# A two-layer trunk with 32 experts per layer, on one core: another order for its weight loads

## The chip, the cores and the metric

The kernel runs on one core of a Trainium2 chip. The metric is the device time of one launch in microseconds; for the kernel before, the median of three runs is 557.69 us.

The engines, as the views name them: PE multiplies matrices (PEld is its weight load, beside it), DVE, ACT and POOL do elementwise work, SP issues nearly all transfers.

## The reference

256 tokens of width 1024 go through two layers. Each is a mixer and a mixture of experts, both with a residual; all in fp32.

```python
for layer in range(2):
    h = rms_norm(x, mix_norm[layer])
    if layer == 0:   # A: window attention with sinks;  B: HGRN2 recurrence
        mix = concat(A(h @ w_in), B(h @ w_in)) @ w_out
    else:            # C: gated DeltaNet;  D: retention
        mix = concat(C(h @ w_in), D(h @ w_in)) @ w_out
    x = x + mix
    t = rms_norm(x, moe_norm[layer])
    # router: best of 4 groups, best 2 of its 8 experts, gate[token, group, expert]
    for grp in range(4):
        hid = silu(einsum('td,edf->tef', t, w_gate[grp])) * einsum('td,edf->tef', t, w_up[grp])
        out = out + einsum('tef,efd->td', hid * gate[:, grp, :, None], w_down[grp])
    x = x + out
```

An expert has gate and up weights of 1024 x 128 each and down weights of 128 x 1024: three loads of 512 KB. All 32 experts of a layer are computed, each for the tokens sent to it, up to 32 places an expert.

## The kernel before

**Products in fp32.** A projection's weights are split into a rounded high part and a rest, on ACT (`split_hi`, L697, WH) and DVE (`split_lo`, L716, WL); PE multiplies three times. The experts' weights are used as they are.

**Weights come through one queue.** SP issues every weight load in program order. A load that must wait for its place (a semaphore wait ahead of it) holds back all loads behind it. The places:

- RAW: four slots of 12 KB a partition. A slot holds a chunk of an in or out projection's weights (up to 384 columns), and later one expert's gate, up and down.
- XG and XD, over the split units WH and WL: four more experts' gate and up, and four more down weights.
- XTRA, XTRB, XTRC: gate and up of three more experts, in space of the mixer and the router.

So there are eleven places for gate and up (`GU_RING = 11`) and eight for down. The loads of experts 0 to 10 go out while the out projection still runs, in an order written out by hand (`experts_in`), each behind the wait that frees its place: a unit split (`unit_lo`, `unit_used`), outputs of a mixer (`b_O`, `c_R`), squares (`m_sq`), the router's logits (`m_lg`).

**The out projection's weights.** In layer 0 they come as three whole chunks in slots 1, 2 and 3 (`chunks_in`, L485). In layer 1 they come as twelve units (a unit is 256 rows of a chunk) through a ring of four places in slot 2 (`UNIT_SLOT`, `unit_in`, L495). ACT's squares of the residual rows (L1062) and the transposed copy HH (L1067) follow the last residual add (DVE, L1439), then the router.

**The experts' stage.** Experts go in eight quads of four. PE's loop over quads is: gather the tokens (L2248), gate and up of quad q + 1 (L2289), down of quad q (L2339), combine (L2361), so a quad's gate products stand ahead of the down products of the quad before it. The loads that reuse a place follow in this order on SP:

```python
for q in range(2, QUADS):
    gate_up_in(q)          # waits for the gate products of quad q - 2, then loads 4 experts' gate and up
    if q > 2:
        down_in(q - 1)     # waits for the down products of quad q - 3, then loads 4 down weights
last_down_in()             # quad 7's down weights, in two halves of 512 columns
```

`gate_up_in(q)` loads experts 4q + 3 to 4q + 6 (the ring has eleven places, so it stands three experts ahead of quad q); for q = 7 that is expert 31 alone. A further expert for tokens that don't fit (`spill_in`) comes between.

Of the kernel before, what the change touches and what calls it, by code (L numbers as in the profile page):

```python
# [17 lines left out]
F32 = mybir.dt.float32  # L18
# [6 lines left out]
P = 128  # L25
T = 256
# [90 lines left out]
def program(nc, x, mix_norm, moe_norm, ev_w_in, ev_w_out, a_q_gain, a_k_gain, a_sinks, b_lb_logits,  # L117
# [4 lines left out]
    with ctx:  # L122
# [137 lines left out]
        PTRS = m.take("PTRS", [P, T], F32R)  # L260
        YL = m.take("YL", [P, D], F32R)
# [113 lines left out]
        landed_value = [16 * sum(slot_at(e) == slot_at(i) for e in range(i + 1)) for i in range(len(plan))]  # L375


        UNIT_SLOT = 2
        UNIT_RING = 4

        def ring_no(i, j):

            return unit_no[i, j] - unit_no[slot_of[1, "out", OUT_UNITS[1][0][0]], OUT_UNITS[1][0][1]]

        def in_ring(i):
            return plan[i][:2] == (1, "out")

        def unit_landed(n):

            chunks = sum(slot_at(e) == n % UNIT_RING for e in range(slot_of[1, "out", 0]))  # L390
            return 16 * (chunks + n // UNIT_RING + 1)
# [22 lines left out]
        def downs(l, q):  # L414

            return (8 * QUADS + 2) * l + 8 * PLACE[q] + (8 if q < QUADS else 2) - (6 if PLACE[q] > PLACE[QUADS] else 0)
# [28 lines left out]
        def _(sp):  # L445
# [41 lines left out]
            def unit_in(n):  # L487

                c, j = OUT_UNITS[1][n]
                _, c0, w = OUT_CHUNKS[c]  # L490
                if n >= UNIT_RING:
                    cc, jj = OUT_UNITS[1][n - UNIT_RING]
                    sp.wait_ge(sem("unit_lo"), unit_no[slot_of[1, "out", cc], jj] + 1)
                o = 768 * (n % UNIT_RING)
                sp.dma_start(RAW[:, UNIT_SLOT, o:o + 2 * w].rearrange("p (k n) -> p k n", k=2),  # L495
                             w_out[1][0, 2 * j * P:2 * (j + 1) * P, c0:c0 + w].rearrange("(k p) n -> p k n", p=P)
                             ).then_inc(sem(f"landed{n % UNIT_RING}"), 16)

            def first_units_in():

                last_in = len(CHUNKS[1]) - 1
                sp.wait_ge(sem("unit_lo"), slot_units[slot_of[1, "in", last_in - 3]])
                for c in range(last_in - 3, last_in + 1):
                    i = slot_of[1, "in", c]
                    sp.wait_ge(sem(f"landed{slot_at(i)}"), landed_value[i])
                for n in range(UNIT_RING):
                    unit_in(n)

            def experts_in(l):
# [27 lines left out]
                def last_down_in():  # L537
# [3 lines left out]
                    for b in range(2):  # L541
                        cs = slice(512 * b, 512 * b + 512)
                        for j in range(4):
                            g, e = divmod(4 * q + j, E)
                            sp.dma_start(down_raw(q, j)[:, cs], moe_w_down[l, g, e][:, cs]).then_inc(sem(f"last_in{b}"), 16)
# [6 lines left out]
                def into_slot(j, m):  # L552

                    i = max(i for i in range(units_through[l] // 4) if slot_at(i) == j)
                    if plan[i][:2] == (l, "out"):
                        w = OUT_CHUNKS[plan[i][2]][2]
                        inside = [jj for jj in range(4) if 2 * jj * w < (m + 1) * D and 2 * (jj + 1) * w > m * D]
                        sp.wait_ge(sem("unit_lo"), max((unit_no[i, jj] + 1 for jj in inside), default=slot_units[before(i)]))
                    elif l == 0:
                        sp.wait_ge(sem("b_O"), 2)  # L560
                    else:
                        sp.wait_ge(sem("c_R"), 2)
                    load("gu_in" if m < 2 else "dn_in", 0, j, m)

                def chunk_free(c, j, ms=range(3)):
                    sp.wait_ge(sem("unit_lo"), slot_units[slot_of[1, "in", c]])
                    for m in ms:
                        load("gu_in" if m < 2 else "dn_in", 0, j, m)

                def ring_free(n, m):  # L570
                    c, j = OUT_UNITS[1][n]
                    sp.wait_ge(sem("unit_lo"), unit_no[slot_of[1, "out", c], j] + 1)
                    load("gu_in" if m < 2 else "dn_in", 0, UNIT_SLOT, m)

# [2281 lines left out]
```

## Time and profile before

| | us |
|---|---|
| median of three runs (lowest, highest) | 557.69 (553.71, 557.84) |
| the profiled execution | 560.13 |
| its span, mean granted clock of PE | 558.3, 0.971 |
| PE busy | 511.4 (92%) |
| DVE, ACT, POOL busy | 284.7, 246.4, 82.5 |

The span runs from the first to the last instruction of the execution; the rest of its time lies around it. The two layers follow each other: experts of layer 0 from about 148 to 246 us, of layer 1 from about 452 to 553. The page's slices show the DMA engines at their full share in both of these stretches and PE at 8 to 9 tenths.

### The profile page before, as it was taken

The numbers are of one execution on the slowest core, as the hardware profiler recorded it, in microseconds if no ns is written. First come the engines' busy times: TensorE is split into PE (matmuls) and PEld (weight loads), VectorE is DVE, ScalarE is ACT, GpSimd is POOL, SyncE is SP. The second block draws the span as 40 slices with busy tenths as digits, with TensorE's granted clock in tenths as the row PEclk, the third lists the DMA queues.
The fourth block names the chain that finished last, engine by engine and source line by source line (L and its number), as shares of the span: only waits on it lengthen the run. The fifth ranks groups of instructions, "written<-read, shape, count | busy, mean of one in ns | idle before, by whom it ended". The sixth has DMA issues, their size and how long they took to land.

```text
span 558.3 us, 11283 instructions
## 1 busy us (share of the span) xinstructions
PE 511.4 (92%) x4756; PEld 422.4 (76%) x4756; DVE 284.7 (51%) x536; ACT 246.4 (44%) x479; POOL 82.5 (15%) x101
## 2 busy tenths in 40 slices
PE   5999999999897988999999999999989889499985
PEld 5999999997663646549999999799988657155642
DVE  2669988756311211147899535687647721121113
ACT  5667578664342323146554734322437524123311
POOL 5814821100000000012000750011110000000000
PEclk9999999997998997999999999899999999789999
DMA  9992233679999999989554333000436999999992
GB/s 315 298 358 81 83 144 115 224 263 413 394 406 409 409 408 409 350 295 314 162 181 156 113 114 114 1 4 2 155 111 204 407 409 408 409 409 409 408 362 81
DMA packets 56996, 143.88 MB, mean 258 GB/s; under 512 B 4612, under 2 KB 29408, under 8 KB 56816
## 3 DMA queue, kind: packets, MB, share of 16 engines
q1 hardware_dynamic: 55792, 141.68, 67.9%
q0 software_dynamic: 976, 1.38, 1.0%
q8 instruction: 39, 0.64, 0.5%
q10 hardware_dynamic: 176, 0.07, 0.1%
q14 instruction: 13, 0.11, 0.1%
HBM read 142.07 MB, written 1.05 MB: 256 GB/s over the span
## 4 chain that ended last, share of the span: by engine, by line
PE 61%; DMA 13%; DVE 11%; ACT 6%; SPq 6%; issue 2%; ACTq 0%; DVEq 0%
DMA RAW<-moe_w_down 8%; PE PS L2289 7%; PE PS L720 6%; PE PS L722 6%; PE PS L721 6%; SPq L516 4%; PE PS L2248 3%; PE PS L756 3%; PE PS L757 3%; PE PS L758 3%; PE PS L2339 3%; DMA XD<-moe_w_down 3%; SPq L518 3%; DVE SL L1447 2%; PE PS L2456 2%
## 5 line engine op out<-in xcount | busy, mean ns | idle before, releaser
L720 PE MATMUL PS<-WH,HTH 128*128 128x384 f32 (+2 forms) x272 | 90.7, 333 | 4.1 <-DVE WL L716 2.1
L716 DVE TENSOR_TENSOR WL<-RAW,WH 128x768 fp32r<-128x768 f32 (+2 forms) x84 | 77.2, 955 | 23.3 <-ACT WH L697 23.0
L722 PE MATMUL PS<-WH,HTL 128*128 128x384 f32 (+2 forms) x272 | 87.6, 322 | 0.0
L721 PE MATMUL PS<-WL,HTH 128*128 128x384 f32 (+2 forms) x272 | 87.5, 322 | 0.0
L697 ACT ACTIVATE WH<-RAW 128x768 fp32r<-128x768 f32 (+2 forms) x84 | 63.1, 798 | 3.5 <-PE PS L722 2.1
L1447 DVE SCALAR_TENSOR_TENSOR HID<-SIL,MW,PS 128x128 f32<-128x128 f32 x18 | 6.3, 347 | 108.8 <-ACT SIL L1117 108.8
L720 PEld LDWEIGHTS PS<-WH,HTH 128*128 128x128 f32 x272 | 51.3, 189 | 5.6 <-issue 2.9
L721 PEld LDWEIGHTS PS<-WL,HTH 128*128 128x128 f32 x272 | 51.4, 189 | 0.0
L722 PEld LDWEIGHTS PS<-WH,HTL 128*128 128x128 f32 x272 | 51.3, 188 | 0.0
L1439 DVE TENSOR_TENSOR YL<-PS,YH 128x512 fp32r<-128x512 f32 (+1 forms) x34 | 23.5, 691 | 48.2 <-ACT YH L1133 40.8
L756 PE MATMUL PS<-HTH,WH 128*128 128x256 f32 x160 | 45.9, 287 | 0.4 <-DVE HTL L1447 0.4
L757 PE MATMUL PS<-HTL,WH 128*128 128x256 f32 x160 | 45.2, 283 | 0.0
L758 PE MATMUL PS<-HTH,WL 128*128 128x256 f32 x160 | 45.2, 283 | 0.0
L1117 ACT ACTIVATE SIL<-PS,MW 128x128 f32<-128x128 f32 x18 | 6.6, 368 | 74.3 <-PE PS L2289 63.8
L2289 PE MATMUL PS<-RAW,GT 128*32 128x256 f32 x384 | 36.8, 384 | 1.9 <-ACT GT L1098 1.9
L1133 ACT ACTIVATE YH<-PS 128x512 fp32r<-128x512 f32 x32 | 19.1, 597 | 41.6 <-PE PS L2339 41.6
L2289 PE MATMUL PS<-XG,GT 128*32 128x256 f32 x384 | 36.9, 382 | 0.0
L2339 PE MATMUL PS<-RAW,HIDT 128*32 128x512 f32 x128 | 18.9, 718 | 13.8 <-DMA RAW<-moe_w_down 13.8
L756 PEld LDWEIGHTS PS<-HTH,WH 128*128 128x128 f32 x160 | 30.6, 191 | 0.8 <-DVE HTL L1447 0.8
L2361 PE MATMUL PS<-YH,PTR 128*128 128x512 f32 x64 | 26.5, 413 | 5.2 <-DVE YL L1439 4.9
L757 PEld LDWEIGHTS PS<-HTL,WH 128*128 128x128 f32 x160 | 30.7, 192 | 0.0
L758 PEld LDWEIGHTS PS<-HTH,WL 128*128 128x128 f32 x160 | 30.7, 192 | 0.0
(374 smaller groups left out, 1085.6 us busy)
## 6 DMA issues: line engine op xcount, KB each, us to landing
RAW<-moe_w_down SPq DMA_DIRECT2D x32, 512.0 KB, 13.4
RAW<-od_w_in SPq DMA_DIRECT2D x9, 1536.0 KB, 7.1
RAW<-moe_w_gate SPq DMA_DIRECT2D x24, 512.0 KB, 7.2
RAW<-moe_w_up SPq DMA_DIRECT2D x24, 512.0 KB, 9.2
XD<-moe_w_down SPq DMA_DIRECT2D x24, 512.0 KB, 12.8
XG<-moe_w_gate SPq DMA_DIRECT2D x24, 512.0 KB, 10.6
XG<-moe_w_up SPq DMA_DIRECT2D x24, 512.0 KB, 12.2
RAW<-ev_w_in SPq DMA_DIRECT2D x5, 1536.0 KB, 14.1
```

What stands on the lines that cost most here:

```text
L697: done(nc.scalar.activation(hi, raw, ACT.Copy, scale=1.0 if gain is None else gain), "unit_hi")
L716: done(nc.vector.tensor_tensor(out=lo, in0=raw, in1=hi.bitcast(F32), op=ALU.subtract), "unit_lo")
L720: nc.tensor.matmul(ps, ah, bh, start=start, stop=False)
L721: nc.tensor.matmul(ps, ah, bl, start=False, stop=False)
L722: return nc.tensor.matmul(ps, al, bh, start=False, stop=stop)
L756: nc.tensor.matmul(PS[:, bank, 0:T], wh[:, kk, cs], HTH[:, k, :], start=k == first, stop=False)
L757: nc.tensor.matmul(PS[:, bank, 0:T], wh[:, kk, cs], HTL[:, k, :], start=False, stop=False)
L758: last = nc.tensor.matmul(PS[:, bank, 0:T], wl[:, kk, cs], HTH[:, k, :], start=False, stop=k == final)
L1439: return nc.vector.tensor_tensor(out=out, in0=a, in1=b, op=op)
L2289: last = mm(PS[s, 0, T * (t % 2):T * (t % 2) + T], GT[:, k, o + s.start:o + s.stop], w, start=k == 0, stop=k == KT - 1)
L2339: done(mm(PS[s, 2 + b, :], HIDT[:, t % 2, s], down_raw(q, j)[:, 512 * b:512 * b + 512], start=True, stop=True), "dn")
L2361: mm(bank, at_, YH[:, 512 * b:512 * b + 512], start=t == 0, stop=False)
```

## The change

In three parts.

Layer 0's out projection takes its weights in units through a ring too (slot 1 in layer 0, slot 2 in layer 1), so slots 2 and 3 take experts as soon as the in projection's last chunks are split. The functions get the layer as an argument, and a unit's count of landings is worked out per layer.

XTRC lies behind the mixer's tiles, and the squares' output JK lies in the place of another tile (`hh`), written in eight runs of 48 or 32 columns. So XTRB and XTRC are loaded without waiting for the squares: in layer 0 behind slot 0, in layer 1 after unit 8.

After quad 0's gates, each quad's down weights go out right behind the gate and up weights that were loaded with them in one turn of the loop, a turn earlier than before. Quad 7's down weights come in three pieces (512, 256, 256 columns), and its down, high part, low part and combine go by the same pieces.

```diff
-        JK = at("JK", [P, NT, D], m.at)
+        JK = at("JK", [P, NT, D], hh)
...
-        XTRC = m.take("XTRC", [P, 2 * D])
...
+        m.at = max(m.at, mix + (NT * 2064 + 12 * (T + 4) + 12 * T) * 4)
+        XTRC = m.take("XTRC", [P, 2 * D])
...
-        UNIT_SLOT = 2
+        UNIT_SLOT = (1, 2)
...
+        LAST_PIECES = ((0, 512, 2), (512, 256, 3), (768, 256, 0))
...
-                def extra_in():
-
-                    sp.wait_ge(sem("m_sq"), 6 * (l + 1))
-                    for j in (2, 0):
-                        for m in range(2):
-                            load("gu_in", 2, j, m)
-                    sp.wait_ge(sem("m_lg"), l + 1)
+                def extra_in(j):
+
                     for m in range(2):
-                        load("gu_in", 2, 1, m)
+                        load("gu_in", 2, j, m)
...
-                    for b in range(2):
-                        cs = slice(512 * b, 512 * b + 512)
+                    for n, (c0, w, _) in enumerate(LAST_PIECES):
+                        cs = slice(c0, c0 + w)
...
                 if l == 0:
-                    into_slot(3, 2)
-                    into_slot(1, 0)
-                    into_slot(2, 0)
-                    into_slot(0, 0)
-                    into_slot(0, 1)
-                    into_slot(0, 2)
-                    into_slot(3, 0)
-                    into_slot(1, 1)
-                    into_slot(1, 2)
+                    chunk_free(6, 2)
+                    chunk_free(7, 3)
+                    for n in range(4, 8):
+                        unit_in(l, n)
+                    into_slot(0, "b_O", 2)
+                    extra_in(2)
+                    extra_in(0)
+                    for n in range(8, 12):
+                        unit_in(l, n)
                     down_into_units(0)
-                    into_slot(2, 1)
                     down_into_units(1)
                     into_units(1)
-                    into_slot(2, 2)
+                    ring_free(9, 0)
+                    ring_free(10, 1)
+                    ring_free(11, 2)
                     down_into_units(2)
-                    into_slot(3, 1)
                     down_into_units(3)
...
                 else:
                     chunk_free(7, 3)
                     chunk_free(8, 0)
-                    unit_in(4)
-                    unit_in(5)
-                    into_slot(1, 0)
-                    into_slot(1, 1)
-                    into_slot(1, 2)
-                    for n in range(6, 12):
-                        unit_in(n)
+                    unit_in(l, 4)
+                    unit_in(l, 5)
+                    into_slot(1, "c_R", 2)
+                    unit_in(l, 6)
+                    unit_in(l, 7)
+                    unit_in(l, 8)
+                    sp.wait_ge(sem("c_O"), 4)
+                    extra_in(2)
+                    extra_in(0)
+                    for n in range(9, 12):
+                        unit_in(l, n)
...
-                extra_in()
+                sp.wait_ge(sem("m_lg"), l + 1)
+                extra_in(1)
                 spill_in(l)
                 for q in range(2, QUADS):
                     gate_up_in(q)
-                    if q > 2:
-                        down_in(q - 1)
+                    if q < QUADS - 1:
+                        down_in(q)
                 last_down_in()
...
             for l in range(layers):
                 chunks_in(l, "in")
-                if l == 0:
-                    chunks_in(l, "out")
-                else:
-                    first_units_in()
+                first_units_in(l)
...
-                        done(nc.scalar.activation(JK[:, i, c0:c0 + w], X[:, i, c0:c0 + w], ACT.Square, scale=1.0 / 32,
+                        done(nc.scalar.activation(JK[:, i, :].rearrange("p (k q) -> p k q", k=KT)[:, :, c0 // KT:(c0 + w) // KT],
+                                                  X[:, i, c0:c0 + w].rearrange("p (k q) -> p k q", k=KT), ACT.Square, scale=1.0 / 32,
...
+                    if q == QUADS - 1:
+                        pe.wait_ge(sem("y_lo"), values(l, t))
+                        for n, (c0, w, bank) in enumerate(LAST_PIECES):
+                            last_landed(pe, l, n)
```

`into_slot(j, ready, n)` now waits for the semaphore `ready` and loads all three weights of slot j's expert; `chunk_free(c, j)` is that for chunk c of the in projection.

**The order on SP, layer 0, from the out projection's weights on.** A row is a load: its line, where it goes and from what, its size, and what SP waits for ahead of it. Before:

```order
L485 DMA RAW<-ev_w_out 128x8x384 [waits unit_lo] x2
L485 DMA RAW<-ev_w_out 128x8x256 [waits unit_lo]
L518 DMA RAW<-moe_w_down 128x1024 [waits unit_lo]
L516 DMA RAW<-moe_w_gate 128x1024 [waits unit_lo] x2
L516 DMA RAW<-moe_w_gate 128x1024 [waits b_O]
```

And after:

```order
L509 DMA RAW<-ev_w_out 128x2x384 x3
L533 DMA RAW<-moe_w_gate 128x1024 [waits unit_lo]
L533 DMA RAW<-moe_w_up 128x1024
L535 DMA RAW<-moe_w_down 128x1024
L533 DMA RAW<-moe_w_gate 128x1024 [waits unit_lo]
L533 DMA RAW<-moe_w_up 128x1024
L535 DMA RAW<-moe_w_down 128x1024
L509 DMA RAW<-ev_w_out 128x2x256 [waits unit_lo] x2
L509 DMA RAW<-ev_w_out 128x2x384 [waits unit_lo] x2
L533 DMA RAW<-moe_w_gate 128x1024 [waits b_O]
L533 DMA RAW<-moe_w_up 128x1024
L535 DMA RAW<-moe_w_down 128x1024
```

Whole chunks of the out projection stood ahead of the first expert; now four of its units do, then two whole experts, then further units. Behind the last row of the second piece the loads of XTRC and XTRB follow, then units 8 to 11.

**The order on SP, layer 1, at the last units of the out projection.** Before:

```order
L516 DMA RAW<-moe_w_gate 128x1024 [waits c_R]
L516 DMA RAW<-moe_w_up 128x1024 [waits c_R]
L518 DMA RAW<-moe_w_down 128x1024 [waits c_R]
L495 DMA RAW<-od_w_out 128x2x384 [waits unit_lo] x2
L495 DMA RAW<-od_w_out 128x2x256 [waits unit_lo] x4
```

And after:

```order
L509 DMA RAW<-od_w_out 128x2x384 [waits unit_lo] x2
L509 DMA RAW<-od_w_out 128x2x256 [waits unit_lo]
L533 DMA XTRC<-moe_w_gate 128x1024 [waits c_O]
L533 DMA XTRC<-moe_w_up 128x1024
L533 DMA XTRB<-moe_w_gate 128x1024
L533 DMA XTRB<-moe_w_up 128x1024
L509 DMA RAW<-od_w_out 128x2x256 [waits unit_lo] x3
```

Four loads for XTRC and XTRB now stand between units 8 and 9; before, they stood behind the squares, after all other loads of that stretch but XTRA's.

**The order on SP at the end of a layer's experts (here layer 0).** The row's lines are those of the loads of quad 5 to 7. Before:

```order
L518 DMA XD<-moe_w_down 128x1024 [waits dn]
L518 DMA XD<-moe_w_down 128x1024 x3
L516 DMA XTRA<-moe_w_gate 128x1024 [waits gu]
L516 DMA XTRA<-moe_w_up 128x1024
L518 DMA RAW<-moe_w_down 128x1024 [waits dn]
L518 DMA RAW<-moe_w_down 128x1024 x3
L545 DMA XD<-moe_w_down 128x512 [waits dn]
L545 DMA XD<-moe_w_down 128x512 x7
```

And after:

```order
L533 DMA XTRB<-moe_w_gate 128x1024
L533 DMA XTRB<-moe_w_up 128x1024
L535 DMA RAW<-moe_w_down 128x1024 [waits dn]
L535 DMA RAW<-moe_w_down 128x1024 x3
L533 DMA XTRA<-moe_w_gate 128x1024 [waits gu]
L533 DMA XTRA<-moe_w_up 128x1024
L557 DMA XD<-moe_w_down 128x512 [waits dn]
L557 DMA XD<-moe_w_down 128x512 x3
L557 DMA XD<-moe_w_down 128x256 x8
```

Expert 31's gate and up (XTRA) stood ahead of quad 6's four down loads (RAW) and now stand behind them; quad 7's last down loads (XD) remain the last. In each earlier turn, too, a quad's four down loads moved ahead of the next turn's eight gate and up loads: quad 2's stood behind sixteen of these after quad 0's gates and now stand behind eight.

## Rows read from the trace of the kernel before

**Rows 1.** Stretches: us, busy us (instructions) of PE PEld DVE ACT POOL, PEclk, DMA share, GB/s.

```profile
148.50:233.80 85.30, 76.28 (x732) 48.55 (x736) 14.72 (x38) 25.47 (x59) 0.00 (x0) 0.94 1.02 401
452.80:540.80 88.00, 75.09 (x744) 46.37 (x747) 14.63 (x38) 25.46 (x59) 0.00 (x0) 0.94 1.02 406
...
178.76:182.01 3.25, 3.25 (x17) 0.72 (x17) 0.51 (x1) 0.60 (x1) 0.00 (x0) 0.58 1.03 410
...
213.57:221.10 7.53, 7.53 (x42) 7.40 (x42) 1.11 (x5) 3.11 (x7) 0.00 (x0) 0.64 1.03 410
487.34:490.98 3.64, 3.64 (x17) 0.72 (x17) 0.69 (x1) 0.60 (x1) 0.00 (x0) 0.50 1.03 410
```

**Rows 2.** PE in order of time: start, us, instructions, idle time before them, releaser.

```profile
178.76 3.25 PE L2339 MATMUL PS<-RAW,HIDT 128*32 128x512 f32 x16 [3.30 <-DMA RAW<-moe_w_down]
211.03 2.54 PE L2339 MATMUL PS<-RAW,HIDT 128*32 128x512 f32 x16 [2.60 <-DMA RAW<-moe_w_down]
...
226.97 1.90 PE L2339 MATMUL PS<-XD,HIDT 128*32 128x512 f32 x16
...
487.34 3.64 PE L2339 MATMUL PS<-RAW,HIDT 128*32 128x512 f32 x16 [7.91 <-DMA RAW<-moe_w_down]
```

**Rows 3.** The chain that ended last, layer 0: start, us, step.

```profile
163.44 15.08 DMA RAW<-moe_w_down
...
194.73 16.06 DMA RAW<-moe_w_down
...
223.57 3.59 PE PS L2289 x64
...
233.50 3.59 PE PS L2289 x64
```

**Rows 4.** The same chain, layer 1.

```profile
471.18 15.91 DMA RAW<-moe_w_down
...
517.81 15.29 DMA XD<-moe_w_down
...
539.90 3.59 PE PS L2289 x64
```

**Rows 5.** Issues of expert gate loads between 97 and 103, and their time to landing.

```profile
L516 SPq DMA_DIRECT2D RAW<-moe_w_gate x3: 328/328/341, 97.4 to 102.6; - x3
...
DMA to landing us min/median/max: 3.5/3.5/4.3
```

**Rows 6.** The same for load 1 of layer 0.

```profile
L516 SPq DMA_DIRECT2D RAW<-moe_w_gate x1: 338/338/338, 148.5 to 148.5; - x1
...
DMA to landing us min/median/max: 4.3/4.3/4.3
```

**Rows 7.** The same for load 1 of layer 1.

```profile
L516 SPq DMA_DIRECT2D RAW<-moe_w_gate x1: 338/338/338, 452.8 to 452.8; - x1
...
DMA to landing us min/median/max: 7.7/7.7/7.7
```

**Rows 8.** The same for units 8 and 9 of layer 1's out projection.

```profile
L495 SPq DMA_DIRECT2D RAW<-od_w_out x2: 367/367/367, 414.5 to 415.5; - x2
...
DMA to landing us min/median/max: 2.6/2.8/3.0
```

**Rows 9.** ACT and DVE in order of time, the end of layer 1's out projection.

```profile
420.33 1.13 ACT L697 ACTIVATE WH<-RAW 128x512 fp32r<-128x512 f32 x2
...
425.80 0.72 ACT L697 ACTIVATE WH<-RAW,PT 128x512 fp32r<-128x512 f32 x1 [1.72 <-DMA RAW<-od_w_out]
...
427.45 1.65 ACT L1067 ACTIVATE HH<-X 128x768 fp32r<-128x768 f32 x1
...
423.16 1.02 DVE L1439 TENSOR_TENSOR X<-PS,X 128x384 f32<-128x384 f32 x2 [0.37 <-PE PS L722]
```

**Rows 10.** ACT in order of time, the first squares of layer 0.

```profile
119.40 0.53 ACT L1062 ACTIVATE JK<-X 128x384 f32<-128x384 f32 x1 [2.48 <-DVE X L1439]
```

**Rows 11.** DVE in order of time, the last adds of layer 1.

```profile
551.51 2.48 DVE L1439 TENSOR_TENSOR X<-PS,X 128x512 f32<-128x512 f32 x4
```

More of the change, by code:

```diff
@@ L372, in chunk_done, with unit_landed @@
             eng.wait_ge(sem("unit_used"), slot_units[slot_of[layer, what, c]])
-        landed_value = [16 * sum(slot_at(e) == slot_at(i) for e in range(i + 1)) for i in range(len(plan))]
-        UNIT_SLOT = 2
+        landed_value = [16 * (3 * plan[i][0] + sum(slot_at(e) == slot_at(i) for e in range(i + 1) if plan[e][1] == "in"))
+                        for i in range(len(plan))]
+        UNIT_SLOT = (1, 2)
         UNIT_RING = 4
         def ring_no(i, j):
-            return unit_no[i, j] - unit_no[slot_of[1, "out", OUT_UNITS[1][0][0]], OUT_UNITS[1][0][1]]
+            l = plan[i][0]
+            return unit_no[i, j] - unit_no[slot_of[l, "out", OUT_UNITS[l][0][0]], OUT_UNITS[l][0][1]]
         def in_ring(i):
[L386 to L391, printed above, removed]
+            return plan[i][1] == "out"
+        def unit_landed(l, n):
+            chunks = sum(slot_at(e) == n % UNIT_RING for e in range(slot_of[l, "out", 0]) if plan[e][1] == "in")
+            return 16 * (chunks + 3 * l + n // UNIT_RING + 1)
         GU_RING = 11
@@ L550, in down_in, with into_slot, chunk_free @@
                         load("dn_in", q, j, 2)
[L552 to L560, printed above, removed]
-                    else:
[L562 to L567, printed above, removed]
+                def into_slot(j, ready, n):
+                    sp.wait_ge(sem(ready), n)
+                    for m in range(3):
                         load("gu_in" if m < 2 else "dn_in", 0, j, m)
+                def chunk_free(c, j):
+                    into_slot(j, "unit_lo", slot_units[slot_of[l, "in", c]])
                 def ring_free(n, m):
-                    c, j = OUT_UNITS[1][n]
-                    sp.wait_ge(sem("unit_lo"), unit_no[slot_of[1, "out", c], j] + 1)
-                    load("gu_in" if m < 2 else "dn_in", 0, UNIT_SLOT, m)
+                    c, j = OUT_UNITS[l][n]
+                    sp.wait_ge(sem("unit_lo"), unit_no[slot_of[l, "out", c], j] + 1)
+                    load("gu_in" if m < 2 else "dn_in", 0, UNIT_SLOT[l], m)
                 def unit_free(r):
@@ L679, in unit_views @@
                 o = 768 * (ring_no(i, j) % UNIT_RING)
-                return RAW[:, UNIT_SLOT, o:o + 2 * w], WH[:, u, 0:2 * w], WL[:, u, 0:2 * w]
+                return RAW[:, UNIT_SLOT[layer], o:o + 2 * w], WH[:, u, 0:2 * w], WL[:, u, 0:2 * w]
             return RAW[:, s, 2 * j * w:2 * (j + 1) * w], WH[:, u, 0:2 * w], WL[:, u, 0:2 * w]
@@ L1129, in y_hi @@
                         done(nc.scalar.activation(YH[0:2 * CAP, 0:512], PS[0:2 * CAP, 2, :], ACT.Copy), "y_hi", 2)
+                        return
+                    if t == PARTS - 1:
+                        for n, (c0, w, bank) in enumerate(LAST_PIECES):
+                            act.wait_ge(sem("dn"), downs(l, QUADS - 1) - 4 * (2 - n))
+                            done(nc.scalar.activation(YH[:, c0:c0 + w], PS[:, bank, 0:w], ACT.Copy), "y_hi")
                         return
@@ L2331, in down @@
                         return
+                    if q == QUADS - 1:
+                        pe.wait_ge(sem("y_lo"), values(l, t))
+                        for n, (c0, w, bank) in enumerate(LAST_PIECES):
+                            last_landed(pe, l, n)
+                            for j in range(4):
+                                s = slice(CAP * j, CAP * j + CAP)
+                                done(mm(PS[s, bank, 0:w], HIDT[:, t % 2, s], down_raw(q, j)[:, c0:c0 + w], start=True, stop=True), "dn")
+                        return
                     for b in range(2):
-                        if q == QUADS - 1:
-                            pe.wait_ge(sem(f"last_in{b}"), 64 * (l + 1))
                         if t:
-                            pe.wait_ge(sem("y_lo"), 2 * (PARTS * l + t - 1) + b + 1)
+                            pe.wait_ge(sem("y_lo"), values(l, t - 1) + b + 1)
                         for j in range(4):
@@ L2356, in combine @@
                         return
+                    if t == PARTS - 1:
+                        for n, (c0, w, _) in enumerate(LAST_PIECES):
+                            pe.wait_ge(sem("y_lo"), values(l, t) + n + 1)
+                            for i in range(NT):
+                                bank, at_ = PS[:, 4 + 2 * i + c0 // 512, c0 % 512:c0 % 512 + w], PTR[:, q % 4, i * P:(i + 1) * P]
+                                mm(bank, at_, YH[:, c0:c0 + w], start=False, stop=False)
+                                last = mm(bank, at_, YL[:, c0:c0 + w], start=False, stop=n != 1)
+                                if n != 1:
+                                    done(last, "comb")
+                        return
                     for b in range(2):
-                        pe.wait_ge(sem("y_lo"), 2 * (PARTS * l + t) + b + 1)
+                        pe.wait_ge(sem("y_lo"), values(l, t) + b + 1)
                         for i in range(NT):
```

58 lines of the change are left out of this document (37 added, 21 removed).

## The prediction

> **What bounds the kernel now.** I read the table of stretches first. From 148.5 to 233.8 (layer 0) and from 452.8 to 540.8 (layer 1) the DMA share is 1.02 and the rate 401 and 406 GB/s [rows 1]: in both expert stages the queue of expert weights never runs dry. PE is busy for 76.28 of 85.30 us and 75.09 of 88.00 us there. So the stages have two near-bounds: bytes, and PE.
>
> Next, the chain of what ended last, with PE's waits beside it. PE stands still in three places, each time at the second product (down) of an even quad, for its down weights: 3.30 us before 178.76 and 2.60 before 211.03 in layer 0, 7.91 before 487.34 in layer 1 [rows 2]. In layer 1 the down weights of quad 5 land only at 517.81 + 15.29 = 533.10 [rows 4]. After such waits PE is also slow: the 16 passes of a down product take 3.25, 2.54 and 3.64 us where an unhindered one takes 1.90 [rows 2]; the first and the third ran at a granted clock of 0.58 and 0.50 (0.50 is the 1.2 GHz level, 1.00 the 2.4 GHz one) [rows 1].
>
> The third view is the order on SP, since all weights go through that one queue. I number the 512 KB loads of a layer that reuse a place, from the first gate load after quad 0's gates (issued at 148.5 in layer 0 and 452.8 in layer 1 [rows 6, 7]). There are 66: 42 of gate and up, 24 of down. In the old order quad 2's down weights end as load 20, quad 4's as 44, quad 5's as 56, expert 31's gate and up as 58, quad 6's down as 62.
>
> **The pace of the queue.** In layer 1 load 20 landed at 471.18 + 15.91 = 487.09 and load 56 at 533.10 [rows 4]: 46.0 us for 36 loads, 1.278 us each. Load 62 therefore landed near 533.10 + 6 x 1.278 = 540.8. In layer 0 load 20 landed at 178.52 and load 44 at 210.79 [rows 3], 1.6 us more than 24 x 1.278; load 62 near 210.79 + 18 x 1.278 = 233.8. The Trainium skill, "DMA: Bandwidth & Descriptors", section Specifications, puts the HBM limit per core at about 358 GB/s; at that rate (my estimate) 61 loads would take 89 us. The trace has 406 GB/s in this stage, and the measurement decides.
>
> **What the change moves, and its price.**
>
> *Down weights ahead.* Quad 2's down weights become loads 9 to 12, quad 4's 33 to 36. At 1.278 us, that is 10.2 us earlier each, more than any of the three waits. These stalls go. But the same places and the same 66 loads remain, and expert 31's gate and up, load 58 before, is now load 62. Quad 7's gate products, the last long piece on PE, cannot start until it lands. Before, they started at 233.50 and 539.90 [rows 3, 4], close to where load 62 landed anyway (233.8 and 540.8). So the stall is not removed: it moves to quad 7's gates. Between quad 6's gates (which need load 50) and quad 7's lie 12 loads, 15.3 us, but PE has only 233.50 - 223.57 = 9.9 us of work there [rows 3]: it will idle some 5.4 us just before the end of each layer.
>
> *Loads that start earlier.* Layer 0's output weights in units free slots 2 and 3 at chunk boundaries; XTRB and XTRC no longer wait for the squares. That fills places early, but there are only eleven for gate and up and eight for down, all full before quad 0's gates finish. Load 1 still waits for these gates. What can be won is the queue ahead of it: load 1 took 4.3 us from issue to landing in layer 0 [rows 6] and 7.7 in layer 1 [rows 7], against 3.5, the least and the median of three loads that went out one by one between 97.4 and 102.6, with little ahead of them [rows 5]. So at most 0.8 and 4.2 us. I take all of it: four 512 KB loads (5.1 us) leave the queue ahead of load 1 in each layer.
>
> *Load 62 in the new kernel.* Layer 0: 233.8 - 0.8 = 233.0, or up to 1.6 us less if the slow stretch between loads 20 and 44 doesn't return. Against 233.50, quad 7's gates gain 0.5 to 2.1 us; I take 1.0, nearer the end that needs nothing new. Layer 1: 540.8 - 4.2 = 536.6, gain 3.3 us, less what the next item costs.
>
> *The last output units of layer 1.* Four 512 KB loads now go out ahead of unit 9. Unit 8 was issued at 414.5, unit 9 at 415.5, landing 3.0 us later, at 418.5 [rows 8]. The extras go out from 414.9 on: the first lands 3.5 us later [rows 5], at 418.4, the fourth at 418.4 + 3 x 1.278 = 422.2, unit 9 half a load behind it, 422.9. ACT split units 8 and 9 by 420.33 + 1.13 = 421.46, two in 1.13 us; later it stood idle 1.72 us for unit 11, and DVE's residual add started at 423.16 [rows 9]. Unit 9's split would now end at 423.5 and its low part, on DVE, some 0.7 later: the add moves by up to 1.1 us. Behind it are the squares, the transposed copy (ACT at 427.45), the router and so quad 0's gates; ACT's later chain, released at 425.80 by unit 11 [rows 9], covers most of that. Cost 0 to 1.1, I take 0.3: layer 1 gains 3.0.
>
> *The last output units of layer 0.* Slot 0 comes free with B's outputs at 102.6, where its first load stands in the old order [rows 5]. The new order puts seven loads there, slot 0's three and the four extras: the last lands near 102.6 + 3.5 + 6 x 1.278 = 113.7, units 8 to 11 behind it (two of 384 columns and two of 256, 1.25 MB or 2.5 loads, 3.2 us) near 117.0. ACT had split the last weights by 116.92: it idled 2.48 us before the squares at 119.40 [rows 10]. The delay of about 1 us lies under that idle time: nothing. Without this cover it would cost that 1 us.
>
> *JK in the place of HL.* The same six squares per layer, their output written in eight runs instead of one. The nearest row is the transposed copy HH, also eight runs: 1.65 us for 768 columns, 0.83 for 384, where a square of 384 takes 0.53 [rows 9, 10]. Only the last two squares of a layer stand behind the last add. Bounds: nothing to 2 x 0.3 = 0.6 us a layer; HH's elements lie apart and a run of JK's lie together, so I take nothing.
>
> *Three last pieces.* The same columns on PE, one more ACT and one more DVE instruction, which spares half of the last low part. A 512-column operation of DVE takes 2.48 / 4 = 0.62 us there [rows 11]. Bounds: half of one saved to half of one lost; I take nothing. Load 66 lands 4 x 1.278 = 5.1 us after load 62, and quad 7's gates and quad 6's down product (3.59 + 1.90 us [rows 2, 4]) come before it is needed.
>
> *The clock.* The waits of 3.30, 2.60 and 7.91 us were each followed by matmuls at half clock. Price: 3.25 - 1.90 = 1.35 us, 3.64 - 1.90 = 1.74 us; in the middle case 2.54 - 1.90 = 0.64 at once, and then 7.53 us at a mean clock of 0.64 [rows 1], so 7.53 x 0.36 = 2.7 lost: 3.3 in all. The 5.4 us wait ahead of quad 7's gates will pay this once a layer, with nothing behind it to absorb it. I take 1.7 (range 0 to 3.3). The Trainium skill, "TensorE: Matmul & The Clock Gate", section HAM oscillation, has this as a rule against such a schedule: a wait for DMA between bursts of matmuls makes the next burst start cold, and half of the throttled time is lost. By that rule 3.64 us at 0.50 lose 1.82; the row gives 1.74.
>
> **Sum.** Layer 0: -1.0 + 1.7 = +0.7. Layer 1: -3.0 + 1.7 = -1.3. Together -0.6 us. The profiled execution has a span of 558.3 us inside 560.1; the median of the runs is 557.69, so I set the sum against the median: 557.1.
>
> **Rivals.**
> 1. *The stalls really vanish* (faster). The three waits (13.8 us [rows 2]) and their clock cost (1.35 + 3.3 + 1.74) are 20.2 us: 537.5. For it: PE is 92% busy over the span. Against: a queue at 1.02 share cannot deliver load 62 earlier. Even half of it needs a shorter path to quad 0's gates. Chance 0.10.
> 2. *The clock holds through the new wait* (slightly faster): -1.0 - 3.0 = 4.0 less, 553.7; at the edges 2.1 + 3.3 = 5.4, 552.3. For: the wait may be spread over the gates of quads 5, 6 and 7, each part shorter than the 2.60 us that cost the clock. Chance 0.17.
> 3. *Layer 1's units come too late* (slower). If the extras need more than about 2 us above my 422.2, ACT's split of unit 11 passes 426.5, quad 0's gates move one for one, and the PE idles in the output projection long enough to lose the clock (1.35 to 3.3). Price 2 + 1.7 + the loss of layer 1's gain: 561 to 564. Chance 0.11.
> 4. *Forecast*: wash. Chance 0.62.
>
> **Range.** Best edge -5.4: 552.3; worst of the forecast -0.5 - 2.2 + 6.6 = +3.9: 561.6. I give 551.8 to 561.6, about 8 in 10. One per cent (5.6 us) is about what a measurement of this kernel can tell. Below 552.1: rival 1 and a little of rival 2 and of the forecast, 0.17. Above 563.3: part of rival 3 and unknown costs, 0.09. Within: 0.74.
>
> **What would show it.** PE no longer waits at the down products of quads 2 and 4; instead a wait of 4 to 6 us for expert 31's weights ahead of quad 7's gates in both layers, at about 232 and 537, and a granted clock near 0.5 behind it. Load 1 lands 3.5 us after its issue in both layers, still issued near 148.5 and 452.8; the DMA share stays at 1.0 until load 66. The forecast is wrong if quad 7's gates start before 230 or 534 (places freed earlier than I see), if the clock stays at 1.00 there, or if load 1 of layer 1 is issued after 454.3.

## The result and the profile after

The changed kernel takes 560.5 us, the one before 556.55 us (medians of 20 runs each): the ratio is 1.0061, with a 95% interval of 1.0039 to 1.0083. One of the 20 runs of after took 731.58 us at a clock of 0.636 and is left out of the ratio, which is not the quotient of the two medians (1.0071). The change makes the kernel 0.6% slower. The forecast was 557.1 us against 557.69, a gain of 0.1%. The time lies in the range, but on the other side of no change.

The profiled execution of after took 559.74 us, with a span of 557.7 and a granted clock of 0.978 (before: 560.13, 558.3 and 0.971). So the two profiled executions differ by -0.4 us, where the medians differ by +3.95. That gap is part of the answer below.

The table of stretches of after, columns as in [rows 1]: the experts of both layers from load 1 to quad 7's gates, and then these gates alone.

```profile
148.50:232.00 83.50, 71.69 (x724) 46.61 (x724) 14.63 (x38) 25.47 (x59) 0.00 (x0) 0.98 1.01 399
455.50:538.70 83.20, 71.71 (x728) 46.64 (x730) 14.63 (x38) 25.48 (x59) 0.00 (x0) 0.99 1.01 401
232.00:237.58 5.58, 5.58 (x68) 3.16 (x72) 0.00 (x0) 0.00 (x0) 0.00 (x0) 0.65 0.75 249
538.66:544.50 5.84, 5.84 (x68) 3.23 (x72) 0.00 (x0) 0.00 (x0) 0.00 (x0) 0.62 0.71 237
```

The queue is full as before (1.01). From load 1 to the start of quad 7's gates it is 1.5 and 3.9 us less than before (85.0 and 87.1 us there, to 233.50 and 539.90; the stretches of [rows 1] end a little later), and PE's clock is higher, 0.98 and 0.99 against 0.94. But quad 7's gates, 3.59 us in [rows 3, 4], now take 5.58 and 5.84 at a clock of 0.65 and 0.62. The chain that ended last shows why (L2309 is the line of the gate products in after; "issue" is time for which the view names no releaser):

```profile
144.71 3.66 PE PS L2309 x64
...
214.41 2.24 issue
216.65 3.66 PE PS L2309 x64
...
226.63 5.38 issue
232.00 5.58 PE PS L2309 x64
...
451.70 3.66 PE PS L2309 x64
...
521.74 1.57 issue
...
533.30 5.36 issue
538.66 5.84 PE PS L2309 x64
```

The waits ahead of the down products [rows 2] are gone. In their place PE waits 5.38 and 5.36 us ahead of quad 7's gates and 2.24 and 1.57 ahead of quad 6's. The view doesn't name what it waits for; the landing of load 62, expert 31's up weights, fits to 0.1 us: issued at 216.3 in layer 0, it lands 15.6 us later, at 231.9 (in layer 1 issued at 522.8, landing 15.8 us later, at 538.6):

```profile
L533 SPq DMA_DIRECT2D XTRA<-moe_w_up x1: 1074/1074/1074, 216.3 to 216.3; - x1
...
DMA to landing us min/median/max: 14.8/15.2/15.6
```

Load 1 of layer 1 now finds the queue nearly empty (7.7 us in [rows 7]):

```profile
L533 SPq DMA_DIRECT2D RAW<-moe_w_gate x1: 339/339/339, 455.5 to 455.5; - x1
...
DMA to landing us min/median/max: 3.4/3.4/3.4
```

It is issued 2.7 us later, though (452.8 before). Unit 9 of the output weights, behind the four extra loads, lands 7.6 us after its issue at 417.1, at 424.7; ACT idles 3.56 us for it, and PE 1.64 us for the residual add behind it. The landing, and ACT and PE in order of time:

```profile
L509 SPq DMA_DIRECT2D RAW<-od_w_out x1: 664/664/664, 417.1 to 417.1; - x1
...
DMA to landing us min/median/max: 7.6/7.6/7.6
```

```profile
424.72 0.63 ACT L703 ACTIVATE WH<-RAW 128x512 fp32r<-128x512 f32 x1 [3.56 <-DMA RAW<-od_w_out]
...
427.06 0.88 PE L2217 MATMUL PS<-CT,X 128*128 128x128 f32 x6 [1.64 <-DVE X L1451]
```

### The profile page after: what moved, and what is told of

It is laid out like the page before. It is cut to its first block, busy times and chain, and to the rows that moved or that the text cites. A ratio compares the mean times of both kernels' runs of the same rounds, so it can differ in the third digit from the quotient of the medians.

```text
span 557.7 us, 11361 instructions
## 1 busy us (share of the span) xinstructions
PE 508.3 (91%) x4780; PEld 424.1 (76%) x4780; DVE 284.8 (51%) x538; ACT 246.8 (44%) x481; POOL 82.5 (15%) x101
## 4 chain that ended last, share of the span: by engine, by line
PE 73%; DVE 12%; ACT 6%; issue 5%; DMA 2%; SPq 0%; POOL 0%; ACTq 0%; DVEq 0%
PE PS L2309 11%; PE PS L726 6%; PE PS L728 6%; PE PS L727 6%; PE PS L2268 5%; PE PS L2365 4%; PE PS L762 3%; PE PS L764 3%; PE PS L763 3%; PE PS L2397 3%; PE PS L2398 2%; DVE SL L1459 2%; PE PS L2492 2%; DVE WL L722 2%; PE PS L2288 1%
## 5 line engine op out<-in xcount | busy, mean ns | idle before, releaser
L2309 PE MATMUL PS<-XG,GT 128*32 128x256 f32 x384 | 40.6, 406 | 10.7 <-issue 10.7
L2309 PE MATMUL PS<-RAW,GT 128*32 128x256 f32 x384 | 36.5, 380 | 5.7 <-issue 3.8
L1451 DVE TENSOR_TENSOR YL<-PS,YH 128x512 fp32r<-128x512 f32 (+2 forms) x36 | 23.4, 660 | 28.4 <-ACT YH L1145 14.4
L2309 PEld LDWEIGHTS PS<-XG,GT 128*32 128x32 f32 x384 | 20.2, 117 | 21.9 <-issue 15.7
L2309 PEld LDWEIGHTS PS<-RAW,GT 128*32 128x32 f32 x384 | 19.2, 110 | 13.6 <-issue 4.6
L2309 PE MATMUL PS<-XTRA,GT 128*32 128x256 f32 x96 | 25.8, 430 | 2.2 <-issue 2.2
## 6 DMA issues: line engine op xcount, KB each, us to landing
XG<-moe_w_up SPq DMA_DIRECT2D x24, 512.0 KB, 13.8
```

Of the source, the lines that this page charges most:

```text
L1451: return nc.vector.tensor_tensor(out=out, in0=a, in1=b, op=op)
L2309: last = mm(PS[s, 0, T * (t % 2):T * (t % 2) + T], GT[:, k, o + s.start:o + s.stop], w, start=k == 0, stop=k == KT - 1)
```

## The experiments

The expectations speak of a theory T, and it changed on the way. In run 1 it is only that the profile of before held larger stalls than usual. In runs 2, 3 and 5, expected at the same time, layer 1 pays ahead of its experts for the late unit (unit 9, behind the extras, the loads of XTRC and XTRB), and the new order pays at the end of each layer (the wait for expert 31 and the clock behind it) about what the old order pays at its own stalls. Run 3 refuted the last part. From run 4 on the theory is that the new order costs more than the old one, at the end of each layer. Its rivals: the order is neutral, as predicted; the extras give as much as they take; the profiled executions are typical and the loss lies where the trace doesn't show it. Times below are medians with the ratio to the kernel before, timed beside it, and its 95% interval.

**1. The kernel before again** (no edit).

> The kernel before, unchanged, for a second profiled execution. Theory T: the profiled execution of before (560.13 us) lies 3.6 us above the median of twenty runs (556.55), so its stalls are larger than usual; a second profile shows a span near 554.6, and the wait ahead of quad 2's down product in layer 1 (7.91 us there) or the stretches at half clock (30.7 us there) are smaller, by 3 to 4 us together. Rival R: the stalls are the same in every execution (7.91 within 0.5 us, half clock within 3 us) and the difference lies before the experts. The ratio to before is 1.000 either way.

Measured: 557.08 us, ratio 0.9996 [0.9965, 1.0028]; the profiled execution 558.73 us, its span 556.9, clock 0.975. PE's down products of quad 2:

```profile
180.47 3.64 PE L2339 MATMUL PS<-RAW,HIDT 128*32 128x512 f32 x16 [5.15 <-DMA RAW<-moe_w_down]
...
485.76 3.33 PE L2339 MATMUL PS<-RAW,HIDT 128*32 128x512 f32 x16 [7.03 <-DMA RAW<-moe_w_down]
```

The stalls are there in each execution, 5.15 and 7.03 us now where [rows 2] has 3.30 and 7.91; the 2.60 us wait of quad 4 has not come back. So neither side of the expectation holds in full. What differs is the clock. Among 27 runs of before timed in this set it lies between 0.970 and 0.987, with a median of 0.979, and a line through them falls by 2.9 us for each 0.01 (4.1 and 3.1 in the two sets timed later). The execution on which the prediction was built (0.971) was among the slowest.

**2. Layer 1's extras behind unit 11.**

```diff
                     unit_in(l, 8)
-                    sp.wait_ge(sem("c_O"), 4)
-                    extra_in(2)
-                    extra_in(0)
                     for n in range(9, 12):
                         unit_in(l, n)
+                    sp.wait_ge(sem("c_O"), 4)
+                    extra_in(2)
+                    extra_in(0)
```

> The kernel after, with layer 1's loads of XTRC and XTRB moved behind unit 11 of the output weights. Theory T: unit 9 lands near 418.5 instead of 424.7, the 1.64 us wait of PE at 427.06 is gone and quad 0's gates of layer 1 stand at 449 to 449.5 instead of 451.7; 2.0 to 2.7 us less than after, ratio to before about 1.002. Rival: four loads behind the units meet the loads of the freed places, load 1 lands 2 us later and quad 7's gates stand where they stood (538.7); ratio 1.006.

Measured: 556.87 us, ratio 1.0004 [0.9976, 1.0031], 0.6% less than after. ACT and PE at the same place, in order of time:

```profile
419.11 1.14 ACT L703 ACTIVATE WH<-RAW 128x512 fp32r<-128x512 f32 x2
...
423.85 0.81 PE L2217 MATMUL PS<-CT,X 128*128 128x128 f32 x6
```

Units 8 and 9 are split without a gap again, the wait of PE is gone. By the ratios the late unit costs 3.2 us, with intervals that hold the 2.0 to 2.7 of theory T. The traces agree with it: quad 0's gates of layer 1 start 4.1 us earlier than in after (447.56), but this execution was 1.4 us ahead before unit 9 (ACT reaches the projection's last pieces at 416.96, not 418.39), which leaves 2.7. Load 1 of layer 1 takes longer here, as the rival said (5.2 us from issue to landing, not 3.4), but quad 7's gates still start 3.2 us earlier, at 535.42.

**3. The old loop in the kernel after.**

```diff
                     gate_up_in(q)
-                    if q < QUADS - 1:
-                        down_in(q)
+                    if q > 2:
+                        down_in(q - 1)
```

> The kernel after with the old loop (each quad's down weights one turn later), all else as after. Theory T: the wait ahead of quad 7's gates (5.38 and 5.36 us) is gone, 1 to 8 us stand again ahead of the down products of quads 2 and 4; the sum of PE's waits in the experts of a layer stays at 6 to 10 us, so this kernel is within 2 us of after, ratio to before 1.002 to 1.008. Rival: the new order is what costs, ratio 0.996 (before, less the 0.8 and 4.2 us by which load 1 lands earlier, plus 2.7 for layer 1's late unit). Rival that the new order gains: ratio above 1.012.

Measured: 553.42 us, ratio 0.9942 [0.9916, 0.9968]. That is the rival's number, and theory T missed: it had the two orders within 2 us of each other, and the new order costs 1.2%, some 6.6 us. PE's waits at quad 2's down products, and the chain at quad 0's and quad 7's gates:

```profile
177.76 2.38 PE L2365 MATMUL PS<-RAW,HIDT 128*32 128x512 f32 x16 [3.01 <-DMA RAW<-moe_w_down]
...
480.95 3.64 PE L2365 MATMUL PS<-RAW,HIDT 128*32 128x512 f32 x16 [3.43 <-DMA RAW<-moe_w_down]
```

```profile
144.01 3.66 PE PS L2309 x64
...
230.27 3.59 PE PS L2309 x64
...
447.07 3.66 PE PS L2309 x64
...
533.47 3.59 PE PS L2309 x64
```

The trace gives the price by stretches. From the start of quad 0's gates to the end of quad 7's, the old order takes 230.27 + 3.59 - 144.01 = 89.9 us and 90.0 us, the new one 232.00 + 5.58 - 144.71 = 92.9 and 92.8. The difference of 3.0 and 2.8 us is 1.0 and 0.6 of later start, and 2.0 and 2.25 of clock (5.8 us in the two profiled executions, 6.6 by the ratios). With the old order PE reaches quad 7's gates at 230.3 after its stalls, and expert 31's weights (load 58) are there.

**4. The new loop alone, in the kernel before** (the edit of 3 the other way round).

> The kernel before with the new loop alone (each quad's down weights behind the gate and up weights of its turn), nothing else. Theory T: the price of the order does not hang on the rest of the change; waits of 5 us or more ahead of quad 7's gates in both layers, with the half clock, 5.5 to 7 us more than before, ratio 1.010 to 1.012. Rival: with load 1 landing later the old order's stalls are larger in this kernel, and the new order is neutral, as the prediction had it: ratio 0.998 to 1.002.

Measured: 562.54 us, ratio 1.0111 [1.0077, 1.0144], as theory T, changed by run 3, has it. The chain at the end of the layers:

```profile
225.68 5.39 issue
231.07 5.49 PE PS L2289 x64
...
502.75 5.70 issue
508.45 5.04 PE PS L2289 x64
...
533.76 5.36 issue
539.12 5.07 PE PS L2289 x64
```

The same 5.4 us waits and slow gates, without anything else of the change; in this execution there is one more, ahead of quad 5's gates.

**5. Expert 31 ahead of quad 6's down weights.**

```diff
-                    gate_up_in(q)
+                    if q < QUADS - 1:
+                        gate_up_in(q)
+                    if q == QUADS - 2:
+                        gate_up_in(q + 1)
                     if q < QUADS - 1:
                         down_in(q)
```

> The kernel after with expert 31's gate and up ahead of quad 6's down weights, so they are load 58 and quad 6's down weights load 62. Theory T (the wait ahead of quad 7's gates and the half clock behind it are what the new order pays): the gates start 5.1 us earlier, at 227 and 533.6, the wait there is below 1 us, one of 1 to 2 us stands ahead of quad 6's down product, the gates run in 3.6 us instead of 5.6 and 5.8; 4 to 5.6 us less a layer, 8 to 11 in all, ratio to before 0.987 to 0.992. Rival (the queue is the bound whatever stands where): quad 6's down product waits 5 us, the clock falls there too, ratio 1.003 to 1.006.

Measured: 548.9 us, ratio 0.988 [0.9832, 0.9928]. Its table of stretches, quad 7's gates of both layers, and PE at quad 6's down product:

```profile
224.30:227.93 3.63, 3.62 (x64) 2.32 (x64) 0.00 (x0) 0.00 (x0) 0.00 (x0) 1.00 1.04 409
524.60:528.26 3.66, 3.66 (x64) 2.35 (x64) 0.00 (x0) 0.00 (x0) 0.00 (x0) 1.00 1.02 403
```

```profile
229.53 1.93 PE L2368 MATMUL PS<-RAW,HIDT 128*32 128x512 f32 x16 [1.62 <-DMA RAW<-moe_w_down]
```

The gates run at full clock, 3.6 us, and the queue's last wait is 1.62 us (1.60 in layer 1), ahead of a down product whose weights are load 62 now. The gates start 81.9 and 81.8 us after quad 0's, 5.4 and 5.2 us sooner than in after (87.3 and 87.0). The same loads in the same queue, two of them ahead of four others in each layer: 1.8% less than after. Only six runs were timed, and the profiled one, 545.22 us at a clock of 0.994, is the fastest of them.

**6. Filler in the wait.** Twelve matmuls of no use ahead of quad 7's gates (the four there become sixteen).

> The kernel after, with twelve more matmuls of no use (256 columns, 0.43 us each) on PE ahead of quad 7's gates, behind the four that stand there; no load is moved. Theory T: of what the new order costs, 2.0 and 2.25 us are the clock after a wait of 5.4 us. With PE busy in that time the gates start where they started (232.0, 538.7) and run in 3.6 us at a granted clock of 1.0; 4.2 us less, ratio 0.9985. Rival: the clock falls for another reason (the weights in XTRA, the mix of work), the gates stay at 5.6 to 5.8 us; ratio 1.006 to 1.008.

Measured: 562.66 us, ratio 1.0087 [1.0053, 1.0122]. In time it comes out with the rival, but the gates are the theory's. The chain:

```profile
223.42 6.91 PE PS L2414 x32
230.53 3.66 PE PS L2309 x64
...
245.74 3.58 issue
```

and the table of stretches, quad 7's gates of both layers and the start of layer 1:

```profile
230.50:234.20 3.70, 3.67 (x68) 2.70 (x72) 0.00 (x0) 0.00 (x0) 0.00 (x0) 1.00 1.03 344
540.40:544.10 3.70, 3.67 (x68) 2.69 (x72) 0.00 (x0) 0.00 (x0) 0.00 (x0) 1.00 1.06 351
249.31:255.46 6.15, 6.15 (x9) 2.68 (x10) 0.00 (x0) 0.00 (x0) 0.00 (x0) 0.53 0.91 317
```

With PE busy, the gates behind run at 1.00, in 3.66 us. What was won (2.0 us a layer) went at the change of layers: a wait of 3.58 us inside a row of twelve matmuls that wait for nothing, then half clock. Neither profile of after has it. The next run tells whether filler brings it, or the place of the code.

**7. Nine instead of twelve.**

> The kernel after with nine more matmuls of no use ahead of quad 7's gates instead of twelve. Theory: in the kernel with twelve, the gates ran in 3.6 us as expected and the time was lost elsewhere, in a wait of 3.58 us of PE at the change of layers that nothing in the program asked for, beside a transfer of the instruction queue; it hangs on where PE's instructions fall. With nine: the gates of quad 7 run in 3.6 to 4.2 us in both layers; the wait at the change of layers is another (most likely gone), and without it the ratio is 0.998 to 1.002. Rival: filler makes the rest slower by itself (it takes what PE could rest), ratio 1.006 to 1.009 with no such wait.

Measured: 557.5 us, ratio 0.9993 [0.997, 1.0016], as expected: 0.7% less than after with no load moved. The wait of 3.58 us at the change of layers is gone (0.6 are left). The median clock is 0.987, after's 0.972. In layer 1 a wait of 2.37 us stays ahead of quad 7's gates, and they still run in 3.66 us at a clock of 1.00. The chain, layer 0:

```profile
226.44 5.61 PE PS L2414 x26
232.06 3.59 PE PS L2309 x64
```

The Trainium skill, "TensorE: Matmul & The Clock Gate", section HAM oscillation, has the throttled part of a burst behind a DMA wait lose half its time. The trace of after agrees: its product of 5.58 us at 0.65 loses 5.58 x 0.35 = 1.95, and measured are 5.58 - 3.59 = 1.99.

**8. After again** (no edit).

> The kernel after, unchanged, for a second profiled execution. Theory U: what the sum missed is how much time an ordinary execution of each kernel spends at half clock: medians of the granted clock are 0.972 after and 0.980 before, the two profiled ones were 0.978 and 0.971. A second execution shows the waits ahead of quad 7's gates again (5.4 us within 0.2, both layers), half clock in both of these products (5.5 to 6 us each), a span of 558 to 559 and a clock of 0.972. Rival: the wait ahead of quad 7's gates differs by more than 1 us between executions. Ratio to before 1.004 to 1.008 in both.

Measured: 560.01 us, ratio 1.0057 [1.0023, 1.0091], span 556.1, clock 0.974. The waits repeat to 0.03 us:

```profile
223.77 5.39 issue
229.16 5.97 PE PS L2309 x64
...
532.03 5.39 issue
537.41 5.45 PE PS L2309 x64
```

So the wait belongs to the order, and in all eight products of quad 7's gates that stand behind it unfilled (both profiled executions of after, runs 2 and 4) the clock falls: they take 5.05 to 5.97 us, behind waits of 5.36 to 5.39 us and one of 3.74 (run 2, layer 0). Other half-clock stretches come and go between executions. The median clock of after is 0.972 in its first 20 runs and 0.973 here.

**9. Extras behind the squares, old loop.** In both layers the loads of XTRC and XTRB go back behind `m_sq`.

> The kernel after with the old loop, and with the loads of XTRC and XTRB in both layers behind the squares again (as before the change); layer 0's output units and the three last pieces stay. Theory T: the early extras are worth the 0.8 and 4.2 us by which load 1 lands earlier, less the 2.5 us of layer 1's late unit: 2.5 us more than with the old loop alone (553.4), ratio 0.999, and the wait ahead of quad 2's down product in layer 1 is 6 to 8 us again instead of 3.4. Rival: the gain of that kernel came from layer 0's units and the end; ratio 0.990 to 0.994.

Measured: 554.05 us, ratio 0.9929 [0.9898, 0.9961], within the interval of run 3. The theory fell here: 0.999 was expected, and the rival's range holds. Its wait in layer 1 is as expected:

```profile
479.45 3.64 PE L2363 MATMUL PS<-RAW,HIDT 128*32 128x512 f32 x16 [6.11 <-DMA RAW<-moe_w_down]
```

The early extras shorten that wait by 2.7 us (3.43 in run 3), and the late unit takes as much; with the old loop the two together are worth nothing beyond the intervals. So the 0.6% by which run 3 beats the kernel before come from the rest of the change, layer 0's units and what lies at the end; these two were not taken apart.

**10. Old loop, layer 1's extras behind unit 11** (edits of 2 and 3).

> The kernel after with the old loop and with layer 1's XTRC and XTRB behind unit 11. Theory: the price of the late unit does not depend on the order, ratio 0.9942 - 0.0057 = 0.9885, and unit 9 lands near 418.5. Then expert 31 ahead of quad 6's down weights (0.9797 with late extras) is worth 0.9% over the old order and the down weights ahead are a gain when expert 31 does not pay for them. Rival: with the old order the early extras gave as much as they took (0.9942 with them, 0.9929 with them behind the squares), ratio 0.993 to 0.995.

Measured: 550.48 us, ratio 0.9872 [0.985, 0.9895], from five runs: the late unit's price is 0.7% with the old order and 0.6% with the new one, the same within the intervals.

**11. Both mends** (edits of 2 and 5): faster than both kernels.

> The kernel after with both edits: expert 31's gate and up ahead of quad 6's down weights, and layer 1's loads of XTRC and XTRB behind unit 11. Theory T: the two costs are at different places (the end of each layer, and the output projection of layer 1), so they add: ratio 0.988 - 0.0057 = 0.982, about 546 us. Rival: they share the queue, what one gives the other takes back; ratio 0.986 to 0.990.

Measured: 545.04 us, ratio 0.9797 [0.9738, 0.9856], 2.0% less than before and 2.6% less than after, from six runs; the profiled execution, 543.28 us, had a mean clock of 1.00. The costs add. Against run 10, which has the old order, the mended new order is worth some 0.8%, though the two intervals just touch.

## Why the prediction was wrong

**Right: where PE would wait.** It said 5.4 us ahead of quad 7's gates in both layers, near 232 and 537, for expert 31's weights; measured are 5.38 and 5.36, at 232.00 and 538.66. Load 1 lands after 3.6 and 3.4 us (3.5 said). Against quad 0's gates, quad 7's start 1.5 us earlier in layer 0 (87.3 us after them, 88.8 before the change) and 4.0 in layer 1 (87.0, 90.9 before the change); the sum had 1.0 and 3.3. The clock term was 1.7 a layer and measured 2.0 and 2.25.

**Failed: "Cost 0 to 1.1, I take 0.3"** for layer 1's output units. Quad 0's gates of layer 1 moved from 448.96 to 451.70, of which 0.2 had come from layer 0: 2.5 us. Load 1 was issued at 455.5, past the 454.3 that the prediction had named as a sign of being wrong. By the ratios the place of the extras costs 0.6 to 0.7% (runs 2 and 10). Two things went wrong in this step. The fourth extra load landed at 423.9, not 422.2: the first landed at 419.2, not 418.4, and the next three took 1.57 us each and not 1.278. And the step named ACT's later chain as cover. That cover held (ACT's split of unit 11 ends at 426.78, 426.52 before the change), but it leaves out what stands behind the late add on PE: the add starts at 425.99 instead of 423.16, PE's transposes (L2217) wait for it, and PE's last chunk of the projection waits behind them in program order. Of ACT's wait of 3.56 us, 1.64 reached PE in this way. By the router's first products the loss is 1.7 us; the other 0.8 comes behind them, where the clock is 0.90 (435.32 to 451.70) and before the change was 1.00. Rival 3 had the late units and the clock, with a chance of 0.11 and a price near what was paid, but by another path, ACT's split of unit 11.

**Failed: the sum's base.** Each term was a difference from one execution of before, at a clock of 0.971, then added to a median. That execution held a loss that the second profile doesn't show: the wait of 2.60 us at quad 4 and the 3.3 us of clock behind it. In the profiled pair after has the higher clock, by 0.007. The medians have it the other way round: 0.972 to 0.973 for after, 0.977 to 0.981 for before. From the pair to the medians that is a swing of 0.011 to 0.016, at 2.9 to 4.1 us for each 0.01 some 3 to 7 us, and the gap between the pair (-0.4 us) and the medians (+3.95) is 4.35. So the change doesn't trade one clock loss for another of the same size: the usual execution of after spends more time at half clock. That the clock makes this gap is read from how time and clock go together over the runs; why the usual execution of before loses less is not shown. The chance for "the clock holds" (0.17) should have been set against its opposite.

**Not asked: what the order alone is worth.** The sum charged the new order 2 x 1.7 = 3.4 us of clock, where runs 3 and 4 measured 6.6 and 6.2. The prediction counted the shorter queue ahead of load 1 (0.8 and 4.2 us) as a gain of quad 7's gates. With the old loop that gain shortens the stalls in the same way, and PE starts quad 7's gates 86.3 and 86.4 us after quad 0's, against 87.3 and 87.0 with the new loop, and runs them at full clock. The old order spread the queue's lateness over waits of 0.7 to 3.4 us that end before those gates (run 3); the new one collects it ahead of them, with only 4.6 us from their end to the last down product (237.58 to 242.19). That costs 1.1 to 1.2% (runs 3 and 4). The rest of the change is worth 1.3% once the extras stand in a better place (run 10); the order's 1.2% and the late unit's 0.6 to 0.7% use that up and leave the 0.6% by which after is slower.

**The end of the program** was put at nothing and was worth 1.6 us in the profiled pair (from the end of quad 7's gates: 14.8 us before, 13.2 after), but the three pieces don't explain it. SP's four stores of the result, of before and of after:

```profile
552.23 3.18 SPq L669 DMA_DIRECT2D out<-X  x4
```

```profile
553.24 2.12 SPq L675 DMA_DIRECT2D out<-X  x4
```

In before the third store's issue alone takes 1.50 us (0.33 in after), while a transfer of the instruction queue runs, which after doesn't have there. The stretch 553 to 555 of before, queues of the DMA view:

```profile
q8 instruction: 1, 0.02, 4.6%
```

The kernel of run 6 has the three pieces and, with 24 more matmul instructions a layer, that transfer again; its four issues take 3.25 us. It repeats by kernel: with the transfer 3.38 us in run 1, 3.70 in run 4 and 3.47 in run 7, without it 2.12 to 2.13 in runs 2, 3, 8 and 11. That the transfer holds the issue is read from these coincidences; no run moved it alone. So about 1.1 us of the gain seem to belong to where the code happens to lie, and the rest wasn't traced. The squares cost nothing, as said (0.51 and 0.53 us before and after).

The span of the profiled pair fell by 0.6 us, just the predicted sum. That is chance: what the late unit cost beyond the 0.3 us in the sum and the gain at the end, which was not foreseen, nearly cancelled within one pair of executions.

One reading of the rows was incomplete: PE stood still in a fourth place, 1.43 us ahead of quad 5's down product in layer 1 (at 533.38). No term of the sum rests on it; rival 1's 13.8 us would have been 15.2.

## What to carry over

When a full queue feeds an engine, moving a load ahead moves another one back: follow the load that ends last, ask what work is left behind it, and let the queue's lateness end in several small waits early rather than in one ahead of the last long product. Better still, as in run 5, put the load with the long work behind it ahead of those with little. A load put ahead of others costs what waits for those, on every engine that stands in program order behind the first that waits. And build a sum on several executions where the clock varies between them: take the medians of time and clock first, then see whether the profiled execution is one of them.

## What was not expected of the hardware

PE can stand still in the middle of matmuls that wait for nothing: 3.58 us at 245.74 in run 6, with a 16 KB transfer of the instruction queue at 246.9 while the weight queue is full. With three matmuls fewer it was gone. That the transfer is the cause is again a coincidence in time, not shown. Two kernels that differ only in the number of instructions ahead of such a point can differ by several us, 0.9% between runs 6 and 7.

The granted clock also falls in stretches with no long wait of PE ahead (from 112 us on the longest is 0.34 us in before and 1.35 in after). Between layer 0's out projection and its experts it is 0.50 from 130.3 to 137 in both profiles of before and 0.76 from 137 to 144 in the first profile of after. It is 1.00 in both stretches in the second profile of after and in runs 2, 5, 6 and 11. Quad 0's gates of layer 0 start at 144.7 in the first profile of after, at 142.5 in the second, which is the same kernel, and at 142.4 in run 5.
